# Values products with two key blocks side by side in the TensorE array, and sums of probabilities on GpSimd

**Trace summary.** How to read it: one execution, slowest core, us unless ns; L and a number is a source line. 1 busy time by engine, 2 the same in 40 slices (tenths; PEclk the granted TensorE clock), 3 DMA queues, 4 the chain that set the end, 5 groups by cost and what they waited for, 6 DMA issues and landing times.

```text
span 747.2 us, 12405 instructions; the slowest of 8 cores (741.9 to 747.2 us)
## 1 busy us (share of the span) xinstructions
PE 698.7 (94%) x5116; PEld 672.0 (90%) x5116; DVE 468.1 (63%) x910; ACT 266.5 (36%) x418; POOL 31.3 (4%) x55
## 2 busy tenths in 40 slices
PE   2969999999999999999979999999899999999994
PEld 1969999999999999999968888789699999999993
DVE  6659475758484865256665877676745665555435
ACT  3154242434242423324333333434633333433320
POOL 0000000000000000020210000000000000000003
PEclk9989999999999999999998999999799999999997
DMA  9752222222213201325695557874247544555401
GB/s 265 175 156 82 64 78 62 81 58 64 66 55 87 77 11 54 107 79 155 155 182 124 93 109 139 171 282 141 86 124 249 193 170 171 179 203 180 169 2 59
DMA packets 67401, 92.64 MB, mean 124 GB/s; under 512 B 34368, under 2 KB 57032, under 8 KB 61456
## 3 DMA queue, kind: packets, MB, share of 16 engines
q1 hardware_dynamic: 65392, 84.76, 40.4%
q10 hardware_dynamic: 1952, 7.08, 3.0%
HBM read 76.71 MB, written 13.15 MB: 120 GB/s over the span
## 4 chain that ended last, share of the span: by engine, by line
PE 79%; DVE 7%; SPq 5%; DMA 3%; ACT 3%; issue 2%; POOL 0%; POOLq 0%; DVEq 0%; ACTq 0%
PE psum L803 21%; PE psum L804 21%; PE psum L805 21%; PE psum L968 3%; PE psum L798 2%; SPq L518 2%; SPq L601 1%; PE psum L884 1%; DMA wv_raw<-in_w_tok 1%; PE psum L949 1%; PE psum L848 1%; PE psum L867 1%; SPq L563 1%; DMA s_raw<-in_w_stream 1%; PE psum L859 1%
## 5 line engine op out<-in xcount | busy, mean ns | idle before, releaser
L1867 DVE TENSOR_TENSOR s_lo<-s_raw,s_hi 128x2048 fp32r<-128x2048 f32 x37 | 84.8, 2291 | 72.8 <-ACT s_hi L1412 72.6
L1412 ACT ACTIVATE s_hi<-s_raw 128x2048 fp32r<-128x2048 f32 x35 | 67.1, 1917 | 113.8 <-PE psum L805 113.8
L803 PE MATMUL psum<-h_hi,s_hi 128*128 128x264 f32 x352 | 101.2, 288 | 0.0
L804 PE MATMUL psum<-h_lo,s_hi 128*128 128x264 f32 x352 | 101.0, 287 | 0.0
L805 PE MATMUL psum<-h_hi,s_lo 128*128 128x264 f32 x352 | 100.6, 286 | 0.0
L803 PE MATMUL psum<-hT_hi,wx_hi 128*128 128x256 f32 (+1 forms) x320 | 94.7, 296 | 2.7 <-DVE hT_lo L1525 2.6
L804 PE MATMUL psum<-hT_lo,wx_hi 128*128 128x256 f32 (+1 forms) x320 | 92.9, 290 | 0.0
L805 PE MATMUL psum<-hT_hi,wx_lo 128*128 128x256 f32 (+1 forms) x320 | 92.8, 290 | 0.0
L803 PE MATMUL psum<-hT_hi,wk_hi 128*128 128x256 f32 (+2 forms) x248 | 74.2, 299 | 0.7 <-DVE wk_lo L1520 0.7
L805 PE MATMUL psum<-hT_hi,wk_lo 128*128 128x256 f32 (+2 forms) x248 | 72.5, 292 | 0.0
L804 PE MATMUL psum<-hT_lo,wk_hi 128*128 128x256 f32 (+2 forms) x248 | 72.5, 292 | 0.0
(11 more groups left out here) (272 smaller groups left out, 1535.2 us busy)
## 6 DMA issues: line engine op xcount, KB each, us to landing
s_raw<-in_w_stream SPq DMA_DIRECT2D x37, 1024.0 KB, 6.0
xb<-in_x_win ACTq DMA_DIRECT2D x13, 512.0 KB, 3.9
w_raw<-in_w_ch SPq DMA_DIRECT2D x10, 512.0 KB, 4.2
kB<-k_hi_ch SPq DMA_DIRECT2D x6, 592.0 KB
kA<-k_hi_ch SPq DMA_DIRECT2D x6, 592.0 KB, 6.8
kA<-k_lo_ch SPq DMA_DIRECT2D x6, 592.0 KB, 9.0
v_heads<-v_stage SPq DMA_DIRECT2D x16, 192.0 KB, 2.3
k_hi_ch<-kst_hi SPq DMA_DIRECT2D x8, 384.0 KB, 2.8
```

What stands on the lines that cost most here:

```text
L803: pe.matmul(out, lhs[0], rhs[0], start=first, stop=False)
L804: pe.matmul(out, lhs[0], rhs[1], start=False, stop=False)
L1412: a.activation(s_hi[u % HR][:, :, :], s_raw[u % RR][:, :, :], ACT.Copy).then_inc(s_hi_done, 1)
L1867: v.tensor_tensor(s_lo[u % HR][:, :, :], s_raw[u % RR][:, :, :], raw_view(s_hi[u % HR][:, :, :]), ALU.subtract).then_inc(s_lo_done, 1)
```

**Timings so far.**

- time, median of 3 runs (lowest to highest): 750.14 us (748.52 to 750.23)
- time of the profiled execution: 749.01 us
- its span, slowest core (core 1): 747.2 us
- spans of the 8 cores: 741.9 to 747.2 us
- TensorE busy: 698.7 us (94%)
- VectorE busy: 468.1 us (63%)
- ScalarE busy: 266.5 us (36%)
- GpSimd busy: 31.3 us (4%)
- share of the chain that ended last: PE 79%, DVE 7%, queue of SyncE 5%, DMA 3%, ACT 3%

**Task.**

```python
def fox_attend(q, k, v, c_q, c_k, pos_q, pos_k):
    s = jnp.einsum('bqhd,bkhd->bhqk', q, k).astype(jnp.float32) * (HEAD_DIM ** -0.5)
    s = s + jnp.swapaxes(c_q, 1, 2)[..., :, None] - jnp.swapaxes(c_k, 1, 2)[..., None, :]
    s = jnp.where(pos_k[None, :] <= pos_q[:, None], s, -jnp.inf)
    p = jax.nn.softmax(s, axis=-1)
    return jnp.einsum('bhqk,bkhd->bqhd', p.astype(v.dtype), v)
```

**Patch.** The values product of a key block now takes the 64 value columns alone as weights. Even blocks of a unit write partitions 0 to 63 of the bank, odd blocks partitions 64 to 127. The sums of the probabilities are built by GpSimd, which adds each `probs` buffer into `key_sum` (and the sample's into `head_sum`), one addition a unit. Once a head `fold` makes two matmuls of 320 columns: one adds the two halves of the bank's copy, the other sums `head_sum` over its partitions by a weight of ones. ScalarE copies their result, and VectorE divides as before. ScalarE waits for GpSimd as well as for TensorE before it writes a `probs` buffer again. The steps of GpSimd that the loop had before (`rr`) are put between its additions.

```diff
@@ GpSimd
+        for a in (0, HD):
+            cp.step(g.tensor_copy(halves[a:a + HD, :], ident[a:a + HD, a:a + HD]))
+
+        def add_sums(n):
+
+            h, unit = unit_at(n)
+            x, out = probs[:, n % NP_RING, :], head_sum[h % 2]
+            pool.wait_ge(p_done, n + 1)
+            if n % HU == 0:
+                if h > 1:
+                    pool.wait_ge(o_fold_mm, h - 1)
+                cp.step(g.tensor_tensor(out[:, SLAB:MIX], x[:, 0:DEC], x[:, DEC:2 * DEC], ALU.add))
+                ins = g.tensor_tensor(out[:, SLAB:MIX], out[:, SLAB:MIX], x[:, 2 * DEC:3 * DEC], ALU.add)
+            elif n % HU == 1:
+                cp.step(g.tensor_copy(key_sum[:, 0, :], x[:, 0:SLAB]))
+                cp.step(g.memset(key_sum[:, 1, 0:P], 0.0))
+                ins = g.tensor_copy(key_sum[:, 1, P:SLAB], x[:, SLAB:SLAB + P])
+            else:
+                y = key_sum[:, :, :].rearrange("p n c -> p (n c)")
+                ins = g.tensor_tensor(y, y, x, ALU.add)
+            ins.then_inc(sums_added, 1)
+            pool.wait_ge(sums_added, n + 1 + h)
+            if n % HU == HU - 1:
+                g.tensor_tensor(out[:, 0:SLAB], key_sum[:, 0, :], key_sum[:, 1, :], ALU.add).then_inc(sums_added, 1)
+                pool.wait_ge(sums_added, n + 2 + h)
@@ TensorE, values(n)
             for b, ((kb, q0, w, _), a) in enumerate(zip(unit, unit_columns(unit)[0])):
-                first = n % HU in (0, 1) and b == 0
-                last = b == len(unit) - 1 and n % HU in (0, HU - 1)
-                mm = pe.matmul(bank(o_bank(h))[:, q0:q0 + w], vS[i][:, kb, :], probs[:, n % NP_RING, a:a + w], start=first, stop=last)
+                first = (n % HU, b) in ((0, 0), (0, 1), (1, 0), (2, 1))
+                last = b >= len(unit) - 2 and n % HU in (0, HU - 1)
+                half_ = 0 if n % HU == 1 else (b % 2) * HD
+                mm = pe.matmul(bank(o_bank(h))[half_:half_ + HD, q0:q0 + w], vS[i][:, kb, 0:HD], probs[:, n % NP_RING, a:a + w],
+                               start=first, stop=last)
             mm.then_inc(pv, 1)
+
+        def fold(h):
+
+            pe.wait_ge(o_copied, h + 1)
+            pe.wait_ge(sums_added, SUM_AT[h])
+            pe.wait_ge(a_red, min(h + 2, FH) * NCH)
+            out = bank(A_BANK[1])
+            pe.matmul(out[0:HD, 0:MIX], halves[:, :], o_both[:, :], start=True, stop=True)
+            pe.matmul(out[HD:P, 0:MIX], ones[:, 0:HD], head_sum[h % 2][:, :], start=True, stop=True).then_inc(o_fold_mm, 1)
@@ TensorE, the loop over units, and behind it
+            folded = n // HU - 1 if n % HU == LAG else -1
+            if 0 <= folded < FH - 3:
+                fold(folded)
             if n >= LAG:
                 values(n - LAG)
+            if folded >= FH - 3:
+                fold(folded)
...
+        fold(FH - 1)
@@ ScalarE
             if n >= NP_RING:
-                act.wait_ge(pv, n - NP_RING + 1)
+                m = n - NP_RING
+                act.wait_ge(pv, m + 1)
+                act.wait_ge(sums_added, m + 1 + m // HU)
...
             act.wait_ge(pv, (h + 1) * HU)
-            act.wait_ge(*((o_done, h) if h else (ends_kept, 4)))
+            act.wait_ge(*((o_fold_mm, h) if h else (ends_kept, 4)))
             a.activation(o_both[:, :], bank(o_bank(h))[:, 0:MIX], ACT.Copy).then_inc(o_copied, 1)
+
+        def copy_folded(h):
+
+            act.wait_ge(o_fold_mm, h + 1)
+            if h:
+                act.wait_ge(o_done, h)
+            a.activation(o_fold[:, :], bank(A_BANK[1])[:, 0:MIX], ACT.Copy).then_inc(o_folded, 1)
@@ VectorE
-            dve.wait_ge(o_copied, h + 1)
+            dve.wait_ge(o_folded, h + 1)
             a = (h % 2) * HD
-            ch.step(v.reciprocal(o_inv[:, :], o_both[HD:P, :]))
-            v.tensor_tensor(mT[a:a + HD, 2 + h // 2, :], o_both[0:HD, :], o_inv[:, :], ALU.mult).then_inc(o_done, 1)
+            ch.step(v.reciprocal(o_inv[:, :], o_fold[HD:P, :]))
+            v.tensor_tensor(mT[a:a + HD, 2 + h // 2, :], o_fold[0:HD, :], o_inv[:, :], ALU.mult).then_inc(o_done, 1)
```

More of the change, by code:

```diff
@@ L192 @@
 MAX_AT = 8
+SUM_AT = [(h + 1) * (HU + 1) for h in range(FH)]
 OUT_AT = 7
@@ L322, in build @@
     probs = put("probs", "wk", 0, [P, NP_RING, 512])
+    key_sum = put("key_sums", "wk", NP_RING * 2048, [P, 2, SLAB])
+    head_sum = [put(f"head_sums{i}", "wk", NP_RING * 2048 + 2048 + i * MIX * 4, [P, MIX]) for i in range(2)]
+    o_fold = put("folded_values_and_sums", "wk", NP_RING * 2048 + 2048 + 2 * MIX * 4, [P, MIX])
+    halves = put("halves", "wk", NP_RING * 2048 + 2048 + 3 * MIX * 4, [P, HD])
     RR, HR = 3, 3
@@ L418, in build @@
     o_copied, o_done = sem("o_copied"), sem("o_done")
+    sums_added, o_fold_mm, o_folded = sem("key_sums_added"), sem("o_fold_products"), sem("o_folded")
     a_taken = sem("scan_a_taken")
@@ L767, in _ @@
             g.tensor_copy(to, src).then_inc(ends_kept, 1)
[L770 to L773, removed]
+        for a in (0, HD):
[21 more added lines that the diff above has]
+                pool.wait_ge(sums_added, n + 2 + h)
+        for n in range(NUNITS):
+            add_sums(n)
+            for step, c in DVE_AT.get(n, []):
+                if step == "s":
+                    r = CHUNK[c][0]
+                    pool.wait_ge(ss_done, c + 1)
+                    g.tensor_tensor(rr[0:r, :], ssum[0:r, :], half[0:r, :], ALU.pow).then_inc(rr_done, 1)
         for m, r3, order in ((mom3, rstd3, MID_ORDER), (mom4, rstd4, ROW_ORDER)):
@@ L882, in chunk @@
                 pe.wait_ge(a_red, h * NCH + n - 1)
+            if n == 1 and h > 1:
+                pe.wait_ge(o_folded, h - 1)
             out = bank(A_BANK[n % 2])
@@ L1423, in _ @@
                 copy_values(copied)
+            if copied >= 0:
+                copy_folded(copied)
             if n % HU == MAX_AT and n // HU + 1 < FH:
@@ L1431, in _ @@
         copy_values(FH - 1)
+        copy_folded(FH - 1)
         m_high(3)
```

**Effect.** The edit cost 7.0% of the run time.

The changed kernel took 800.57 us (median of 4 runs, 800.13 to 809.99) against 749.45 us before: 1.070 times as long, 95% interval 1.065 to 1.074. The profiled execution took 800.13 us.

The account below looks back on a forecast made before the run. The prediction took TensorE to bound the attention: about 10 us saved by overlapping values passes, less 6 us for folds and end waits, gives 4 us on the path. It forecast 746 us, range 738 to 757, against 749.45 before.

Parts of the forecast that it names:

- GpSimd's additions are off the path: Sums on GpSimd: an addition of 512 elements estimated at 1.17 us, inside a unit of 1.8 us, so adding no time.
- the shared access to SBUF: GpSimd beside VectorE in the attention: GpSimd may slow VectorE through SBUF; no row shows it, no size given.
- Halves overlap only in part, three steps for four, 0.22 us saved a unit: Values passes, order A, A, B, B: second A runs beside first B, 0.66 us for 0.88; 9.2 us over 7 units, 6 heads.
- three of 0.27: Fold, once a head: four passes of 320 columns, one hidden, 3 x 0.27 = 0.8 us, six times, 5 us.
- The change of width costs nothing: Values products on TensorE: never stated; the prediction gave no cost to switching between full-width and narrow passes.
- The sum, 10 us saved by the overlap less 6 for the folds: Whole attention: 10 us saved less 6 us for folds and end waits gives 4 us, all on the path.
- TensorE bounds the attention, so less work is less time: Attention: TensorE is busy in 14.48 of 15 us, so the time moves with its own work.
- The way to the slow side, no overlap of the halves and 757 us: Values and fold: units stay 0.88 us, fold costs 6 x 1.1 us plus 1 us; slower by over 0.3% had 0.32.

**Why the prediction was wrong.**

The kernel became 7.0% slower (1.065 to 1.074, 800.57 us) where 746 us were forecast with an upper bound of 757. The main cause is that GpSimd's additions hold up VectorE's operations on SBUF, TensorE waits for those, and, with its values products side by side, TensorE then stays at half its clock for tens of microseconds. The numbers that show it: operations of the same size on GpSimd which nothing reads made the kernel before 2.6% slower; side by side products and the fold with no additions made it 1.8% slower; both together made it 5.4% slower, with the granted clock at 0.50 for 58 to 85 us of the attention instead of 6.8 to 10.2. The rest, up to 7.0%, came only when the sums were real. Part of it is known: on five of eight cores the last fold waits 6.3 us for GpSimd. On the two slowest cores there is no such wait but 126 and 130 us at 0.50, and why so many stays open.

- **GpSimd's additions are off the path: this is the step that failed.** An addition was put at 1.17 us inside a unit of 1.8, and the shared access to SBUF was named and given no price. The duration was about right (1.26 us undisturbed, 1.36 on average on the slowest core), but what counts is the neighbour. The two-operand `yo` went from 0.41 to 1.30 us, `pd` from 0.40 to 0.88, a large `s_lo` from 2.29 to 3.24, and a tiny `m_lo` of 16 elements from 0.17 to 1.24, while reductions from the accumulators (0.69) and reciprocals (2.15) did not change. An operation of the kind that suffers loses up to about 1.1 us to an addition, whatever its own size. TensorE's waits for `mx` and `yo` came to 7.3 to 11.6 us by core where they had been 1.9 to 4.8. The Trainium skill, GPSIMD Engine Reference, section Key points, says that the two engines share SBUF interfaces and that VectorE instructions in a 2-port mode or with two SBUF inputs contend; the trace agrees for `yo`, `pd` and `s_lo`, and the prediction should have gone through VectorE's operations with that rule.
- **The clock was left out of the sum.** On the slowest core the attention took 170.7 us, 129.7 of them at 0.50; on a core of the same execution 144.0, with 58.0 at 0.50. That is 26.7 us for 71.7 us more at half clock, 0.37 us for each, so as an estimate the 123 us more than before's 6.8 are 46 of the slowest core's 54 us. Neither part does this alone: additions that nobody reads left 10 to 27 us at 0.50, side by side products 20 to 44, both 58 to 85. Narrow passes one after the other left 3 to 17, so narrowness by itself does not hold the clock down. With half of the full-width values products left out it was 7 to 27, so less work for TensorE may be a part of what side by side products do to the clock; that is not shown.
- **Halves overlap only in part, three steps for four, 0.22 us saved a unit.** The forecast took the order as both passes of a block, then both of the next. In fact the passes start in pairs 7 ns apart, one for each half, and the pairs are 0.26 us apart: two steps for four. Narrow passes one after the other took 1.67 us from the product ahead of them to the second one behind, side by side 1.24: 0.43 us saved instead of 0.22. The fold shows the order too, one pass of each half at 518.17 and one of each at 518.50, two steps of 0.33 us where three of 0.27 were forecast:

```profile
518.17 0.48 PE L1018 MATMUL psum<-head_values_and_sums,halves 128*64 128x320 f32 x1 [0.64 <-ACT head_values_and_sums L1433]
...
518.18 0.48 PE L1019 MATMUL psum<-head_sums,square 128*64 128x320 f32 x1
...
518.50 0.43 PE L1018 MATMUL psum<-head_values_and_sums,halves 128*64 128x320 f32 x1
518.50 0.43 PE L1019 MATMUL psum<-head_sums,square 128*64 128x320 f32 x1
```

  The Trainium skill, TensorE: Matmul & The Clock Gate, Part 3 on packing small matmuls, has small-M products in distinct column groups run concurrently, some 4 ns apart; the trace agrees that they overlap, 7 ns apart here.
- **The change of width costs nothing: not said, but assumed.** Narrow products one after the other, the same number of passes, took 2.3% more than before, 0.33 us a unit for entering and leaving narrow passes, with 3 to 17 us at 0.50. Of the 0.43 us that the overlap saves 0.1 is left, 4 us over 42 units, where 9 were forecast.
- **The sum, 10 us saved by the overlap less 6 for the folds.** Without additions, two cores' attentions were 119.9 us with 20.5 at 0.50 and 129.7 with 43.8; drawn back to 6.8 at the slope between them (0.42 us for each us) this is an estimate of 114 us against 116.5 before. So the forecast of a small gain was near for the side by side part at an unchanged clock, and by luck: twice the overlap and the unpriced change of width largely cancelled.
- **TensorE bounds the attention, so less work is less time.** With every second values product of the full units left out, still 128 columns wide, the kernel took 0.998 times as long (0.996 to 1.001). The attention itself became 9 us shorter on average, half of the 18 us of work that had gone, and the stage behind it 3 to 4 us longer. So the step held by half in the attention and not at all for the slowest core.
- **The way to the slow side, no overlap of the halves and 757 us,** was not the way that it went: the halves overlapped more than forecast.

What stays open is why TensorE, once at 0.50, regains its clock so late with side by side products. No run filled the pauses at the changes of width alone, or took them out with the overlap kept. That the pauses for VectorE set off the low clock is argued from the timeline and from the runs with additions; no run changed these pauses alone, and with side by side products and no additions the clock also fell where TensorE had not paused for more than 0.7 us.

**What to carry to other kernels.**

Before work goes to an idle GpSimd, list VectorE's operations that run meanwhile: those with two SBUF operands, and the large cast, each lost up to about 1.1 us to an addition of 1.26 us, small ones as much as large ones, and if TensorE waits for one of them the cost is on the path. Count a change between full-width and narrow products as a cost of its own. More than four narrow products between two changes should spread that cost; no run here tried it. Where TensorE looks 94% busy before and after, read the granted clock by windows first, for every core.

**What the runs showed of the hardware that was not expected.**

- Entering narrow passes and leaving them costs 0.33 us at clock 1.00. At 0.50 the stretch of 1.24 us around the side by side values takes 2.20, and 2.46 with the full-width values of before (1.33 at clock 1.00).
- A narrow pass and the one in the other half start 7 ns apart, and the passes alternate between the halves, though the program names one product and then the next.
- The contention is mutual: GpSimd's addition of 512 elements takes 1.26 us alone and 2.33 on average beside VectorE's large operations. The two take turns by whole instructions: an operation of 0.17 us took 1.24 and ended 0.03 us behind the addition that it met.
- The loss of one stage differs by core: with one program and the same work, the time at 0.50 in the attention ran from 58.0 to 129.7 us, and the slowest core sets the time.
